# The root of the attention's norm on 128 columns instead of 512, spread to all partitions through DRAM

## The edit

NORM becomes four products of 32 output partitions and 128 columns that stand side by side in the array; so each of four groups of 32 partitions holds a different quarter of the tile's 512 columns. ROOT's Ln and Exp then work on 128x128, and the Exp writes one of two small buffers. SyncE stores one partition of each group to DRAM, waits for that store, and loads the 512 values back to all 128 partitions. LAST waits for this load instead of ROOT; it stands 25 steps behind its tile, where it stood at 19, and at place 9 instead of 7 behind the last tile of a layer. There SyncE issues the trip behind the loads of the three Fourier tables.

```diff
@@ -125,7 +125,7 @@
 LA = 2
 SUMS = 3
 NE = 10
-SCALE_AT, NORM_AT, ROOT_AT, LAST_AT = 11, 15, 17, 19
+SCALE_AT, NORM_AT, ROOT_AT, LAST_AT = 11, 15, 17, 25
 TAPS_AT = ((0, 3, 4, 5, 6, 7, 8, 9, 14, 15, 16, 17), (4, 5, 6, 8, 9, 14, 15, 16))
 NWA = 3
 MODS0 = 4
@@ -225,7 +225,7 @@
             out.append(("SCALE", tn))
         if i == 6:
             out.extend([("NORM", tn), ("ROOT", tn)])
-        if i == 7:
+        if i == 9:
             out.append(("LAST", tn))
     out.append(("ROW", 0))
     out.extend(("SIL", i) for i in range(len(items)))
@@ -282,6 +282,7 @@
     out_d = nc.dram_tensor("out", [128, KD * N], F32, kind="ExternalOutput").ap()
     xs_d = nc.dram_tensor("xs", [128, KD * T], F32).ap()
     rcp_d = nc.dram_tensor("rcp", [2, 4, 256], F32).ap()
+    rs_d = nc.dram_tensor("rs", [2, 4, 128], F32).ap()
 
     es = ExitStack()
     ARENA = 184320
@@ -360,7 +361,8 @@
     Rall = AV(180224, (2, 512), F32)
     ofs = [AV(TA + 6144 + i * 2048, (2, 256), F32) for i in range(2)]
     sqb = [AV(TA + 10240 + i * 1024, (512,), BF16) for i in range(2)]
-    lnb = AV(TA + 12288, (512,), F32)
+    lnb = AV(TA + 12288, (128,), F32)
+    rsq = [AV(TA + 12800 + i * 512, (128,), F32) for i in range(2)]
     rsb = AV(TA + 14336, (2, 256), F32)
     accs = [AV(MIX_O + 18432 + c * 9216, (T,), F32) for c in range(2)]
     AB = AV(0, (NBF + NCB, 512), BF16)
@@ -419,6 +421,7 @@
     st_out = signal("st_out", 16)
 
     a_lam, a_silu_c, a_square, a_shift = signal("a_lam"), signal("a_silu_c"), signal("a_square"), signal("a_shift")
+    st_rs, ld_rs = signal("st_rs", 16), signal("ld_rs", 16)
     a_rs, p_convsq, a_convsil, a_convrs = signal("a_rs"), signal("p_convsq"), signal("a_convsil"), signal("a_convrs")
     a_rstd = signal("a_rstd")
 
@@ -664,7 +667,9 @@
                 u = ps.open(("ss", l, tn), bank)
                 w.wait_ge(d_sq.sem, d_sq.after(n_tile(l, tn)))
                 w.wait_ge(u.emptied, u.before)
-                e.matmul(u.ap, lhsT=ones_bf, rhs=sqb[n_tile(l, tn) % 2], start=True, stop=True).then_inc(u.filled, 1)
+                for g in range(4):
+                    ins = e.matmul(u.ap[32 * g:32 * g + 32, 0:128], lhsT=ones_bf[:, 0:32], rhs=sqb[n_tile(l, tn) % 2][:, 128 * g:128 * g + 128], start=True, stop=True, tile_position=(0, 32 * g))
+                ins.then_inc(u.filled, 1)
 
             for what, arg in att_order(l):
                 if what == "MOD":
@@ -999,11 +1004,11 @@
                 w.wait_ge(u.filled, u.full)
                 if n_t:
                     w.wait_ge(a_rs.sem, a_rs.after(n_t - 1))
-                e.activation(out=lnb, in_=u.ap, func=AF.Ln, scale=1.0 / 128, bias=epsT[:, 0:1]).then_inc(u.emptied, 1)
+                e.activation(out=lnb, in_=u.ap[:, 0:128], func=AF.Ln, scale=1.0 / 128, bias=epsT[:, 0:1]).then_inc(u.emptied, 1)
                 w.wait_ge(u.emptied, u.after)
-                if n_t:
-                    w.wait_ge(d_att.sem, d_att.after(n_t - 1))
-                e.activation(out=rsb.rearrange("p a b -> p (a b)"), in_=lnb, func=AF.Exp, scale=-0.5).then_inc(*a_rs.one())
+                if n_t >= 2:
+                    w.wait_ge(st_rs.sem, st_rs.after(n_t - 2))
+                e.activation(out=rsq[n_t % 2], in_=lnb, func=AF.Exp, scale=-0.5).then_inc(*a_rs.one())
 
 
             for what, arg in att_order(l):
@@ -1282,7 +1287,7 @@
             def att_last(arg):
                 n_t = n_tile(l, arg)
                 p, q0, kbs = att_tiles(l)[arg]
-                w.wait_ge(a_rs.sem, a_rs.after(n_t))
+                w.wait_ge(ld_rs.sem, ld_rs.after(n_t))
                 e.scalar_tensor_tensor(out=mixT[:, 2 * p:2 * p + 2, q0:q0 + 256], in0=ofs[n_t % 2], scalar=gcol[:, l:l + 1], in1=rsb, op0=ALU.mult, op1=ALU.mult).then_inc(*d_att.one())
 
 
@@ -1570,6 +1575,17 @@
             def load_dft(kc):
                 e.dma_start(out=DFT[kc], in_=dft_d[kc]).then_inc(*ld_dft[kc].one())
 
+            def spread_root(tn):
+                n_t = n_tile(l, tn)
+                w.wait_ge(a_rs.sem, a_rs.after(n_t))
+                if n_t >= 2:
+                    w.wait_ge(ld_rs.sem, ld_rs.after(n_t - 2))
+                e.dma_start(out=rs_d[n_t % 2], in_=rsq[n_t % 2][0:128:32, :]).then_inc(*st_rs.one())
+                w.wait_ge(st_rs.sem, st_rs.after(n_t))
+                if n_t:
+                    w.wait_ge(d_att.sem, d_att.after(n_t - 1))
+                e.dma_start(out=rsb.rearrange("p a b -> p (a b)"), in_=rs_d[n_t % 2].rearrange("g q -> (g q)").partition_broadcast(128)).then_inc(*ld_rs.one())
+
 
             for what, arg in att_order(l):
                 if what == "TAKE":
@@ -1583,6 +1599,8 @@
                     if n_t:
                         w.wait_ge(d_scl.sem, d_scl.after(n_t - 1))
                     e.dma_start(out=Rall.rearrange("p a b -> p (a b)"), in_=rcp_d[n_t % 2].rearrange("g q -> (g q)").partition_broadcast(128)).then_inc(*ld_rcp.one())
+                if what == "ROOT":
+                    spread_root(arg)
 
             u = ps[("S", l, ATT_T[l] - 1, len(att_tiles(l)[-1][2]) - 1)]
             w.wait_ge(u.filled, u.full)
@@ -1590,6 +1608,7 @@
             load_dft(1)
             w.wait_ge(t_sum.sem, t_sum.after(sum_no[l * ATT_STEPS0 + ATT_S[l] - 1]))
             load_dft(2)
+            spread_root(ATT_T[l] - 1)
 
             def load_xres(ti):
                 e.dma_start(out=XR[ti], in_=x_tile(xs_d if l else x_d, ti)).then_inc(*ld_xres[ti].one())
```

## The program it belongs to

```python
def diff_attention(q1, q2, k1, k2, v, lam):
    s1 = jnp.einsum('bhqd,bhkd->bhqk', q1, k1) * scale
    s2 = jnp.einsum('bhqd,bhkd->bhqk', q2, k2) * scale
    p = jax.nn.softmax(s1, axis=-1) - lam * jax.nn.softmax(s2, axis=-1)
    return jnp.einsum('bhqk,bhkv->bhqv', p, v)

def rms_norm(x, g):
    return x * lax.rsqrt(jnp.mean(x * x, axis=-1, keepdims=True) + EPS) * g

def finish(o_attn, uf, uc):
    o = rms_norm(o_attn, subln_g) * (1.0 - lam_init)
    yf = fourier_mix(uf, w_fourier)
    yc = conformer_conv(uc, conv_w, conv_b, ln_g, ln_b, w_pw2)
    return jnp.concatenate([o, yf, yc], axis=-1) @ w_out
```

## Where the time went without the edit

| | |
|---|---|
| median of 3 runs | 2359.75 us |
| profiled execution: time, span of the slowest core | 2362.45 us, 2360.9 us |
| TensorE busy, VectorE busy, ScalarE busy | 91%, 55%, 46% of the span |
| 1500 to 1700 us (attention of layer 1): TensorE, VectorE, ScalarE busy | 186.47, 157.32, 186.39 us |
| 400 to 500 us (attention of layer 0): TensorE, VectorE, ScalarE busy | 85.93, 79.87, 78.24 us |
| TensorE's scores waiting for an exp, 250 to 560 us (layer 0) | 12.1 us |
| ScalarE's exps waiting for scores, same stretch | 59.1 us |
| copy of TAKE (L1320), one | 1223 ns |
| LAST (L1286): one, last start | 653 ns, 1773.4 us |
| first Fourier product of layer 1 (L760) | 1778.00 us |

### One profiled run, no edit

One profiled execution on the slowest core, in us unless ns is written; L12 is line 12 of the kernel. 1 busy time (PEld: TensorE's weight loads), 2 busy tenths in 40 slices (PEclk: granted clock), 3 DMA queues, 4 the chain that ended last, 5 costly groups with the idle time before them and its releaser, 6 DMA issues.

```text
span 2360.9 us, 38635 instructions; the slowest of 8 cores (2334.2 to 2360.9 us)
## 1 busy us (share of the span) xinstructions
PE 2148.7 (91%) x13964; PEld 926.9 (39%) x13964; DVE 1304.3 (55%) x1768; ACT 1093.2 (46%) x1396; POOL 180.4 (8%) x193
## 2 busy tenths in 40 slices
PE   1899789899899999999994999999989999999996
PEld 1345233232444545545441443222234444444442
DVE  1454687888455444444453555777773543344447
ACT  2464688789565111111112657999974711111115
POOL 2222000000200000000002230000010000000000
PEclk8999899999999999999996999999999999999998
DMA  9811755432633032031029102000027033203103
GB/s 171 149 54 20 116 91 101 80 64 64 175 125 54 1 54 44 11 54 15 14 93 221 71 19 46 29 28 29 28 104 196 1 54 54 38 17 54 28 1 143
DMA packets 90904, 160.00 MB, mean 68 GB/s; under 512 B 4312, under 2 KB 73440, under 8 KB 85856
## 3 DMA queue, kind: packets, MB, share of 16 engines
q0 software_dynamic: 77456, 73.93, 21.0%
q1 hardware_dynamic: 13264, 83.60, 10.0%
HBM read 213.48 MB, written 17.97 MB: 98 GB/s over the span
## 4 chain that ended last, share of the span: by engine, by line
PE 78%; ACT 6%; DMA 6%; issue 4%; DVE 4%; POOL 1%; another core or an unknown queue 0%; ACTq 0%; DVEq 0%; SPq 0%; POOLq 0%
PE ps L854 26%; PE ps L870 14%; PE ps L646 10%; PE ps L632 6%; PE ps L583 5%; PE ps L831 4%; PE ps L660 3%; PE ps L614 2%; ACT arena L1017 2%; DMA arena<-rcp 2%; DMA arena<-w_ada 2%; PE ps L595 2%; PE ps L543 1%; PE ps L606 1%; DMA rcp<-arena 1%
## 5 line engine op out<-in xcount | busy, mean ns | idle before, releaser
L854 PE MATMUL ps<-arena 128*128 128x512 bf16 (+1 forms) x3168 | 659.3, 369 | 10.2 <-ACT arena L1126 10.2
L1017 ACT ACTIVATE arena<-ps 128x1024 bf16<-128x1024 f32 x580 | 560.9, 1023 | 84.9 <-PE ps L632 82.5
L1126 ACT ACTIVATE arena<-ps 128x512 f32<-128x512 f32 (+1 forms) x198 | 113.0, 573 | 806.6 <-PE ps L854 806.5
L854 PEld LDWEIGHTS ps<-arena 128*128 128x128 bf16 x3168 | 310.5, 98 | 350.0 <-issue 17.1
L1410 DVE TENSOR_TENSOR arena<-ps,arena 128x512 bf16<-128x512 f32 (+1 forms) x198 | 130.7, 662 | 497.4 <-PE ps L854 480.5
L646 PE MATMUL ps<-arena 128*128 128x512 bf16 x1160 | 351.7, 390 | 4.7 <-DVE arena L1320 4.1
L870 PE MATMUL ps<-arena 128*128 128x512 bf16 (+1 forms) x1584 | 338.5, 368 | 6.8 <-DVE arena L1426 5.4
L1426 DVE SCALAR_TENSOR_TENSOR arena<-ps,s_modT,arena 128x512 f32<-128x512 f32 (+1 forms) x432 | 302.8, 719 | 42.8 <-PE ps L870 13.3
L1314 DVE SCALAR_TENSOR_TENSOR arena<-arena,s_vT 128x1024 f32<-128x1024 bf16 (+1 forms) x300 | 317.4, 1118 | 0.0
L632 PE MATMUL ps<-arena 64*128 64x256 bf16 x2320 | 230.5, 278 | 39.6 <-ACT arena L1017 36.6
L870 PEld LDWEIGHTS ps<-arena 128*128 128x128 bf16 x1584 | 152.8, 98 | 183.5 <-issue 23.2
(11 more groups left out here) (110 smaller groups left out, 1477.2 us busy)
## 6 DMA issues: line engine op xcount, KB each, us to landing
arena<-w_ffn POOLq DMA_DIRECT2D x30, 1024.0 KB, 15.3
arena<-w_ada POOLq DMA_DIRECT2D x24, 1024.0 KB, 10.2
arena<-rcp SPq DMA_DIRECT2D x34, 512.0 KB, 3.8
arena<-xT SPq DMA_DIRECT2D x8, 2048.0 KB, 14.0
arena<-xs SPq DMA_DIRECT2D x8, 2048.0 KB, 12.7
arena<-w_in POOLq DMA_DIRECT2D x18, 512.0 KB, 47.6
arena<-dft SPq DMA_DIRECT2D x6, 1453.5 KB, 12.1
xs<-arena SPq DMA_DIRECT2D x4, 2048.0 KB, 7.3
```

The costliest lines, as they stand in the source:

```text
L854: ins = e.matmul(u.ap[:, 0:W], lhsT=wb[:, k, jj * 128:(jj + 1) * 128], rhs=h2T[:, k, t0:t0 + W], start=(k == 0), stop=(k == KD - 1))
L1017: e.activation(out=Ebufs[n_s % NE], in_=ps.pair(u.bank), func=AF.Exp, scale=0.125).then_inc(u.emptied, 1)
L1126: e.activation(out=sgs[n_u % 2][:, 0:W], in_=u.ap[:, 0:W], func=AF.Silu).then_inc(u.emptied, 1)
```

## Forecast, written ahead of the run

In the attention TensorE and ScalarE, taking turns at almost equal pace, were taken to bound the kernel. Savings of 8 + 4 + 2 us less 4 us at the ends gave 10 us less: 2350 us, range 2336 to 2362.

## Timing with the edit

New time over old: 1.0031, so close to no change.

The kernel became slower: the ratio to the kernel before is 1.0031, 95% interval [1.0019, 1.0043], or some 7 us on 2359.75 us. The forecast was 10 us less. The median of its 7 runs is 2371.26 us (lowest 2365.81); the ratio leaves out runs in which one die ran at a lower clock, the median does not. The profiled execution took 2370.21 us, its slowest core (another one than before) 2368.7 us.

A forecast was written before the change was run, and what follows sets the result against it.

The forecast's parts named there:

- 4 us for both ends together: Ends of both layers' attention: the last trip and the Fourier products' last copy were to add about 2 us each.
- 8 in layer 1: Layer 1's attention: the narrower root was to save most of 0.59 us a tile over 15 tiles, 8 us.
- 4 in layer 0: Layer 0's attention: the narrower root was to save 4 us, as TensorE waits only 12.1 us for ScalarE there.
- 2 for the product by ones: TensorE's norm product in the attention: shrinking it was to save about 0.1 us a tile, 2 us in all.
- ScalarE's root comes back as a wait of TensorE's scores: Attention: ScalarE's work besides the exps delays the next scores; in layer 1 about 1.4 us a tile, nearly the root's length.
- 294 each: Root's Ln and Exp: 384 fewer columns at about 0.77 ns were to save 0.29 us in each half, per tile.
- VectorE has slack for a few such misses: Last product of a tile: some 7 to 8 us cover its trip; slow trips miss by 1 to 2 us, which VectorE absorbs.
- the way to 2384 us: Layer 0: each trip misses by 2 us, scaling and norm product slip, queue shared; 17 times 2 us; chance of slower 0.04.
- At the end of each layer the last tile's trip stands behind the Fourier tables ... about 2 us each: Behind each layer's attention: the last tile's trip delays the last product and the Fourier products' last copy, 4 us in all.

## Review

### Why the prediction was wrong

The main cause: the trips through DRAM cost more than the narrow root gained. With the trips left out, and all else of the change kept, the kernel took 0.9932 of the time before; with them 1.0031. The step that failed is the price of these trips: the sum had 4 us for both ends together and nothing for layer 0, and the trips cost some 23 us by the times, 20 by the stages. Stages here are means of the 8 cores, read from one profiled execution of each kernel.

**The gain was right.** The forecast was 14 us (8 in layer 1, 4 in layer 0, 2 for the product by ones), from the view that ScalarE's root comes back as a wait of TensorE's scores. Without trips the kernel gained 16 us, by its stages 13.7: 10.6 in layer 1's attention, 3.4 in layer 0's, and 0.3 lost at the ends. The view holds in layer 1: in the changed kernel the scores' wait for the exp fell from 21.5 to 12.3 us there, and the stage by 9.9 us. In layer 0 the nearness of 3.4 to 4 may be luck: against the old kernel with only the new places, whose layer 0 took 368.1 us, the gain there is 7.1. No row stood behind the 2 us for the product by ones, and no run takes it alone. The root shrank by 320 + 322 ns a tile; forecast were 294 each, taken from instructions of 512 and 1024 columns. 384 columns for 320 ns are 0.83 ns a column. The Trainium skill, page "ScalarE: Activation LUTs", section "What ACT_TABLE_LOAD costs", gives one element per cycle and lane at 1.2 GHz, which is 0.833 ns; the trace agrees.

**"VectorE has slack for a few such misses" was wrong, and it looked at one wait of two.** The prediction asked whether the last product would find its root in time. In layer 1 it always did, up to the last tile but one: the root's load landed 23.5 us behind the take's start, the product stood at 25.4. In layer 0 the last products of the first 16 tiles waited 5.3 us in all; the stage was 3.0 us longer with these waits than with the trips issued and unread, which is within what layer 0 differs by from one execution to another. The loss that the prediction did not price was that the new trip slowed an old one. In layer 0, 1 MB loads of weights are under way, and the trips of the reciprocals are slow there already: over the first 16 tiles their stores took 56.5 us before and 65.9 in the changed kernel, their loads 74.6 and 80.5. With all trips issued and nobody waiting for them, layer 0's attention took 368.5 us against 361.0 without them, and VectorE waited 31.7 us for the reciprocals in the first 16 tiles instead of 23.6. In VectorE's order the small copies that TensorE needs for the modulation stand behind this wait: in one place of the changed kernel's chain a 7.44 us load of the reciprocals leads to the scaling, a copy and TensorE's product. TensorE's granted clock was at the lower of its two levels for 45.7 us of layer 0's attention in the changed kernel, 36.7 us without trips and 32.0 us before (means of the cores). The prediction named this chain (the scaling slips, the trips share a queue) only as the way to 2384 us.

The slowing has two parts. With each unread trip issued behind the next tile's reciprocals instead of ahead, the reciprocals' stores took 56.6 us, as without trips (57.5), and not 63.8: that part is the place. Their loads took 83.7 us, no less than with the trips ahead (81.2; 77.2 without): that part is the traffic. How layer 0's time divides between them is not settled: it took 366.4 us, between 361.0 and 368.5. The Trainium skill, page "DMA: Bandwidth & Descriptors", section "Rules for kernel authors", says that DMAs issued by different engines run on the same 16 DMA engines and interleave; by that, another queue would not free the traffic. No run here used another queue, and what one would do to the place is open.

**"At the end of each layer the last tile's trip stands behind the Fourier tables ... about 2 us each" named the wrong tile and too small a price.** The very last tile's product waited for nothing. It was the tile before it: the later place, 25 steps behind its tile, is never reached there, because pending steps are emptied when the attention ends. So that product stood right behind the last reciprocal, with no convolution taps to cover the trip, and waited 2.7 and 3.5 us (mean of the cores) at the head of the convolution's norm. The stretches grew by 3.0 and 6.0 us. In layer 1 that is more than the wait: 0.7 us came with the new places, and TensorE slowed behind its pause. On the slowest core TensorE sat idle for 4.34 us, its granted clock was then 0.50 (the 1.2 GHz level) from 1762 to 1766 us, and pairs of f32 products took 1.8 to 2.05 us instead of 1.02. With that one product moved behind the fourth subtraction of the norm, the kernel took 0.9996 of the time before, 0.35% (8 us) less than the changed one.

**The sum.** By stages: the narrow root -13.7 us; the trips' traffic and place +10.4 (7.5 of it in layer 0); the waits for them +9.5 (3.0 in layer 0, 6.8 at the ends, -0.3 in layer 1). That makes 6 us more, and the timing shows 7. The times of the slowest core give the waits more, some 17 us, and traffic and place less, some 6. The forecast had 4 us for both losses together. The new places by themselves, with a wide root and no trip, measured 1.0010 [0.9998, 1.0023]: no clear cost.

### What to carry to other kernels

Price a new transfer by what it does to the transfers that are already waited for: look at the stretch with the busiest DMA engines, and at how late the old loads come there already, before asking whether the new one meets its own reader. When steps are placed "so many steps behind", walk through the end of the loop as well, where what is pending is emptied with nothing in between to cover a wait. A saving on the bounding pair of engines can be sized well from their waits for each other (14 us forecast, 16 measured); this one was worth having, and the way of spreading the result lost it.

### What the runs showed of the hardware

The reciprocals' 4 KB store, whose landing lets the next load go out, took 1.7 us for that in layer 1, where the DMA engines were 13% busy. With 1 MB weight loads under way, the store of one tile of layer 0 took 4.8 us (mean of the cores) in the kernel before; issued 3 us behind a 256 KB broadcast load as well, it took 6.6 us in the changed one (7.0 us on the slowest core). In the kernel before, the 56 of all 272 such stores (34 tiles, 8 cores) that were issued while a load of weights was under way took 5.1 us as a mean; the other 216 took 1.7 us but for one tile of each core at 7.4 us.

TensorE on the slowest core behind layer 1's attention, in the changed kernel (stretch, us, busy us, granted clock, DMA share, GB/s); it had been at full clock until the pause, and came back under steady products:

```profile
1754.00:1758.00 4.00, 1.97 (x11) 1.00 0.22 67
1758.00:1762.00 4.00, 1.70 (x2) 0.68 0.99 291
1762.00:1766.00 4.00, 4.00 (x9) 0.50 1.00 416
1766.00:1770.00 4.00, 4.00 (x16) 0.97 1.00 424
```

```profile
1757.34 1.02 PE L706 MATMUL ps<-arena,s_cmatf 128*128 128x512 f32 x2
```

```profile
1760.30 2.05 PE L718 MATMUL ps<-arena,s_cmatf 128*128 128x512 f32 x2 [4.34 <-POOL arena L1516]
1762.14 1.91 PE L711 MATMUL ps<-arena,s_cmatf 128*128 128x512 f32 x2
...
1764.70 1.81 PE L718 MATMUL ps<-arena,s_cmatf 128*128 128x512 f32 x2
```

The second fence is a pair of f32 products in the kernel before, at full clock; the third the first three pairs behind the pause in the changed one. Each of the three took 0.8 to 1.0 us longer, 2.7 us in all on top of the 4.34 us of the pause.
